# Expert gate and up products with the weights as the stationary operand

**Profile.** One profiled execution on the slowest core, in us unless ns is written; L12 is line 12 of the kernel. 1 busy time (PEld: TensorE's weight loads), 2 busy tenths in 40 slices (PEclk: granted clock), 3 DMA queues, 4 the chain that ended last, 5 costly groups with the idle time before them and its releaser, 6 DMA issues.

```text
span 3091.2 us, 50675 instructions
## 1 busy us (share of the span) xinstructions
PE 2967.5 (96%) x20078; PEld 2510.9 (81%) x20078; DVE 2168.7 (70%) x2406; ACT 1418.1 (46%) x1627; POOL 332.7 (11%) x449
## 2 busy tenths in 40 slices
PE   5999999999999999999999998699999999999997
PEld 4899999989999999999999998466666666666665
DVE  5777776656666666574244333899999999999997
ACT  3322233333333333333122222477777777777775
POOL 0011110011101111010011111000100000011001
PEclk9999999999999999999999999899999999999998
DMA  9544433464545454453345334899999999999994
GB/s 401 226 144 128 131 121 102 143 231 153 212 163 194 167 205 171 162 203 129 114 162 192 133 119 155 328 374 393 386 375 387 392 394 393 394 392 376 380 409 153
DMA packets 131269, 756.45 MB, mean 245 GB/s; under 512 B 17552, under 2 KB 27840, under 8 KB 56656
## 3 DMA queue, kind: packets, MB, share of 16 engines
q1 hardware_dynamic: 98832, 636.54, 53.7%
q0 software_dynamic: 32272, 117.53, 12.2%
HBM read 686.87 MB, written 60.58 MB: 242 GB/s over the span
## 4 chain that ended last, share of the span: by engine, by line
PE 82%; DMA 7%; DVE 7%; issue 2%; ACT 1%; POOL 0%; DVEq 0%; SPq 0%; POOLq 0%; ACTq 0%
PE pu L1146 23%; PE pu L1153 11%; PE pu L773 10%; PE pu L774 10%; PE pu L775 10%; PE pt L752 2%; PE pt L955 2%; DMA raw<-in_w_ada 2%; DMA blocks<-in_w_in 2%; PE pu L855 2%; PE pu L858 2%; PE pu L857 2%; PE ps L855 1%; PE ps L858 1%; PE ps L857 1%
## 5 line engine op out<-in xcount | busy, mean ns | idle before, releaser
L2313 DVE TENSOR_TENSOR elo<-ering,ehi 128x2048 fp32r<-128x2048 f32 x384 | 871.7, 2287 | 92.1 <-ACT ehi L1550 88.3
L1550 ACT CAST ehi<-ering 128x2048 fp32r<-128x2048 f32 x384 | 731.4, 1912 | 242.2 <-PE pu L1153 242.1
L773 PE MATMUL pu<-hhi,whi 128*128 128x320 f32 x2144 | 679.8, 317 | 5.9 <-DVE hlo L2064 4.3
L775 PE MATMUL pu<-hhi,wlo 128*128 128x320 f32 x2144 | 663.9, 310 | 0.0
L774 PE MATMUL pu<-hlo,whi 128*128 128x320 f32 x2144 | 663.6, 310 | 0.0
L773 PEld LDWEIGHTS pu<-hhi,whi 128*128 128x128 f32 x2144 | 404.0, 188 | 15.1 <-issue 9.3
L774 PEld LDWEIGHTS pu<-hlo,whi 128*128 128x128 f32 x2144 | 404.1, 188 | 1.6
L775 PEld LDWEIGHTS pu<-hhi,wlo 128*128 128x128 f32 x2144 | 403.7, 188 | 0.0
L1146 PE MATMUL pu<-ehi,xhi 128*80 128x512 f32 x1024 | 320.6, 394 | 0.0
L1146 PE MATMUL pu<-ehi,xlo 128*80 128x512 f32 x1024 | 319.3, 393 | 0.0
L1153 PE MATMUL pu<-elo,xhi 128*80 128x512 f32 x1024 | 276.7, 392 | 0.0
(11 more groups left out here) (383 smaller groups left out, 4545.5 us busy)
## 6 DMA issues: line engine op xcount, KB each, us to landing
ering<-in_w_experts SPq DMA_DIRECT2D x384, 1024.0 KB, 9.7
raw<-in_w_ada SPq DMA_DIRECT2D x96, 1024.0 KB, 7.9
blocks<-in_w_in SPq DMA_DIRECT2D x72, 512.0 KB, 4.3
raw<-in_w_in SPq DMA_DIRECT2D x34, 1024.0 KB, 5.0
raw<-in_w_attn_out SPq DMA_DIRECT2D x16, 1024.0 KB, 5.3
raw<-in_w_out SPq DMA_DIRECT2D x16, 1024.0 KB, 4.9
gates_tanh<-th POOLq DMA_DIRECT2D x32, 320.0 KB, 2.4
gl<-gates_tanh POOLq DMA_DIRECT2D x32, 320.0 KB, 3.5
```

The costliest lines, as they stand in the source:

```text
L773: nc.tensor.matmul(o, whi[:, dk, w:w + 128], hi[:, kt, cols], start=kt == 0, stop=False)
L775: last = nc.tensor.matmul(o, wlo[:, dk, w:w + 128], hi[:, kt, cols], start=False, stop=kt == kts - 1)
L1550: nc.scalar.copy(ehi[:, j % AHEAD, :], ering[:, slot, :]).then_inc(ex_hi, 1)
L2313: nc.vector.tensor_tensor(elo[:, j % AHEAD, :], ering[:, slot, :], ehi[:, j % AHEAD, :].bitcast(F32), ALU.subtract).then_inc(ex_lo, 1)
```

**Timings so far.**

| what | value |
|---|---|
| time, median of 3 | 3095.38 us (3093.86 to 3095.62) |
| the profiled execution's own time | 3092.8 us |
| its span in the profile | 3091.2 us |
| TensorE (PE) busy | 2967.5 us (96%) |
| TensorE weight loads (PEld) | 2510.9 us (81%) |
| VectorE (DVE) busy | 2168.7 us (70%) |
| ScalarE (ACT) busy | 1418.1 us (46%) |
| DMA | 756.45 MB, mean 245 GB/s |

**Task.**

```python
# D_MODEL = 2048, D_EXPERT = 1024, N_EXPERTS = 16
def expert_choice_ffn(h, w_r, b_r, w_g, w_u, w_d):
    ...
    gate, idx = lax.top_k(aff.T, cap)
    xe = xt[idx]
    hid = jax.nn.silu(jnp.einsum('ecd,edf->ecf', xe, w_g)) * jnp.einsum('ecd,edf->ecf', xe, w_u)
    ye = jnp.einsum('ecf,efd->ecd', hid, w_d) * gate[..., None].astype(xe.dtype)
    out = jnp.zeros_like(xt).at[idx.reshape(-1)].add(ye.reshape(-1, D_MODEL))
    return out.reshape(shp)
```

**Change tried.** The gate and up products exchange the roles of their operands. Each 128x128 block of the weights is now stationary, and the gathered rows move: with `ehi` as weights the high and low rows lie side by side in `xc` and move together as 160 columns, with `elo` as weights the 80 high columns move. A unit of gate and up so has 16 matmuls of 160 columns and 16 of 80 in place of 12 of 512. The two results (with high and with low rows) lie in neighbouring columns of PSUM; ScalarE copies the first, VectorE adds the second. `hid` comes out with its features on the partitions, so the four transposes after each half are gone; ScalarE and VectorE split it directly. The routing gate, which belongs to a token, is applied to the down product's result instead. The down product keeps its form, but its sums lie in other PSUM banks.

```diff
--- before.py
+++ after.py
@@ -251,9 +251,8 @@
     idx_all, o = at("idx_all", [SLOTS, NE], U32, o)
     xe, o = at("xe", [SLOTS, ROW], F32, o)
     ysl, o = at("ysl", [SLOTS, D], F32, o)
-    hid, o = at("hid", [SLOTS, 512], F32, o)
-    xhi, o = at("xhi", [128, KT, SLOTS], F32R, o)
-    xlo, o = at("xlo", [128, KT, SLOTS], F32R, o)
+    hid, o = at("hid", [128, 2, 4, SLOTS], F32, o)
+    xc, o = at("xc", [128, KT, 2, SLOTS], F32R, o)
     fsq, _ = at("fsq", [128, 2, 1024], F32, o - 2 * KT * SLOTS * 4)
     fsv, _ = at("fsv", [128, 2, 1024], F32, X0 + 11 * UNIT * 4)
     hthi, o = at("hthi", [128, FT, SLOTS], F32R, o)
@@ -344,6 +343,7 @@
     hid_silu, hid_done = sem("hid_silu"), sem("hid_done")
     y_made, y_free, y_added = sem("y_made"), sem("y_free"), sem("y_added")
     y_last, fin_scaledp = sem("y_last"), sem("fin_scaledp")
+    hid_part, hid_sum = cst_mm, rows_turned
     hot_made, last_mm, last_sum, fin_sqv = attn_lo, post_tr, mix_lo, ln_lo
     last_hi, last_lo = attn_hi, h_lo
     st_mm, sp_hi, sp_lo = sem("st_mm"), sem("sp_hi"), sem("sp_lo")
@@ -413,6 +413,21 @@
         lo, hi = max(0, j - 1), min(NL // 128, j + 2)
         return lo, hi
 
+
+    def sums_at(h, c, t, parts):
+
+        at_ = SLOTS * (2 * t if t < 3 else 2 * c)
+        return (pu[:, 2 + h, :] if t == 3 else (pt if h else pu)[:, c, :])[:, at_:at_ + parts * SLOTS]
+
+    def sums_of(h):
+
+        main = (pt if h else pu)[:, 0:2, 0:6 * SLOTS].rearrange("p c (t x s) -> p c t x s", t=3, x=2)
+        rest = pu[:, 2 + h, 0:4 * SLOTS].rearrange("p (c t x s) -> p c t x s", c=2, t=1, x=2)
+        return (slice(3, 4), rest), (slice(0, 3), main)
+
+    def sums_y(h):
+
+        return (pt if h else pu)[0:SLOTS, 0:2, :]
 
     def unit_of(j, following):
 
@@ -712,7 +727,7 @@
         pool.dma_start(steps64[:, :], a["iota"]).then_inc(rt_loaded, 16)
         for e in range(NE):
             if e + 1 < NE:
-                pool.wait_ge(psu_mm, 4 + TURNS * e)
+                pool.wait_ge(psu_mm, 4 + 4 * e)
                 gather(e + 1)
             if e:
                 pool.wait_ge(y_added, 16 * e)
@@ -1114,14 +1129,6 @@
                                            ident[0:SLOTS, 0:SLOTS])
             last.then_inc(psu_mm, 1)
 
-        def hid_turn(made, turn, bank):
-            pe.wait_ge(hid_done, made)
-            pe.wait_ge(psu_lo, turn + 1)
-            for k in range(4):
-                last = nc.tensor.transpose(ps[:, bank, SLOTS * k:SLOTS * k + SLOTS], hid[:, 128 * k:128 * k + 128],
-                                           ident[0:SLOTS, 0:SLOTS])
-            last.then_inc(psu_mm, 1)
-
         def expert(e, following):
             for j in range(EU):
                 if j in (0, 8):
@@ -1130,6 +1137,8 @@
                     pe.wait_ge(psu_lo, TURNS * e + (3 + j // 2))
                 if j == 16:
                     pe.wait_ge(psu_lo, TURNS * e + 7)
+                if j == (18 if following else 20):
+                    pe.wait_ge(hid_sum, 4 * e + 5)
                 if j == (20 if following else 18):
                     pe.wait_ge(psu_lo, TURNS * e + 8)
                 pe.wait_ge(ex_hi, e * EU + (j + 1))
@@ -1137,26 +1146,35 @@
                 h = n // 8 if n < 16 else 2 + (n - 16) // 4
                 kts = KT if h < 2 else FT
                 k0 = 2 * (n % 8 if h < 2 else n % 4)
-                xh, xl = (xhi, xlo) if h < 2 else (hthi, htlo)
-                for b in range(2):
-                    k = k0 + b
-                    for left in (xh, xl):
+                if h < 2:
+                    columns = [(b, c, t) for b in range(2) for c in range(2) for t in range(4)]
+                    for b, c, t in columns:
+                        w = 1024 * b + 512 * c + 128 * t
+                        nc.tensor.matmul(sums_at(h, c, t, 2), ehi[:, j % AHEAD, w:w + 128],
+                                         xc[:, k0 + b, :, :].rearrange("p x s -> p (x s)"),
+                                         start=k0 + b == 0 and (t == 0 or c == 0 and t == 3), stop=False,
+                                         skip_group_check=True)
+                    pe.wait_ge(ex_lo, e * EU + (j + 1))
+                    for b, c, t in columns:
+                        w = 1024 * b + 512 * c + 128 * t
+                        last = nc.tensor.matmul(sums_at(h, c, t, 1), elo[:, j % AHEAD, w:w + 128], xc[:, k0 + b, 0, :],
+                                                start=False, stop=k0 + b == kts - 1, skip_group_check=True)
+                else:
+                    for b in range(2):
+                        k = k0 + b
+                        for left in (hthi, htlo):
+                            for c in range(2):
+                                w = 1024 * b + 512 * c
+                                nc.tensor.matmul(sums_y(h - 2)[:, c, :], left[:, k, :], ehi[:, j % AHEAD, w:w + 512],
+                                                 start=k == 0 and left is hthi, stop=False)
+                    pe.wait_ge(ex_lo, e * EU + (j + 1))
+                    for b in range(2):
+                        k = k0 + b
                         for c in range(2):
                             w = 1024 * b + 512 * c
-                            nc.tensor.matmul(pu[0:SLOTS, 2 * (h % 2) + c, :], left[:, k, :], ehi[:, j % AHEAD, w:w + 512],
-                                             start=k == 0 and left is xh, stop=False)
-                pe.wait_ge(ex_lo, e * EU + (j + 1))
-                for b in range(2):
-                    k = k0 + b
-                    for c in range(2):
-                        w = 1024 * b + 512 * c
-                        last = nc.tensor.matmul(pu[0:SLOTS, 2 * (h % 2) + c, :], xh[:, k, :], elo[:, j % AHEAD, w:w + 512],
-                                                start=False, stop=k == kts - 1)
+                            last = nc.tensor.matmul(sums_y(h - 2)[:, c, :], hthi[:, k, :], elo[:, j % AHEAD, w:w + 512],
+                                                    start=False, stop=k == kts - 1)
                 last.then_inc(ex_mm, 1)
-                if j == 9:
-                    hid_turn(2 * e + 1, TURNS * e + 4, 0)
-                if j == (17 if following else 16):
-                    hid_turn(2 * e + 2, TURNS * e + 5, 1)
                 if following and 18 <= j < 22:
                     slots_turn(j - 18, 4 * e + (j - 18 + 5), TURNS * e + (j - 12), j % 2)
 
@@ -1549,34 +1567,44 @@
             act.wait_ge(slot_loaded[slot], 32 * e + (16 * (j // ERING + 1) + used_slot(slot)))
             nc.scalar.copy(ehi[:, j % AHEAD, :], ering[:, slot, :]).then_inc(ex_hi, 1)
 
-        def turned_hi(dst, turn, bank):
+        def turned_hi(g, turn):
             act.wait_ge(psu_mm, turn + 1)
-            nc.scalar.copy(dst, ps[:, bank, 0:4 * SLOTS].rearrange("p (k s) -> p k s", k=4)).then_inc(psu_hi, 1)
+            nc.scalar.copy(xc[:, 4 * g:4 * g + 4, 0, :],
+                           ps[:, g % 2, 0:4 * SLOTS].rearrange("p (k s) -> p k s", k=4)).then_inc(psu_hi, 1)
 
         def silu(e, h):
+            act.wait_ge(hid_sum, 4 * e + (2 * h + 3))
+            nc.scalar.activation(hid[:, 0, :, :], hid[:, 0, :, :], ACT.Silu).then_inc(hid_silu, 1)
+
+        def partial(e, h):
             act.wait_ge(ex_mm, e * EU + 8 * (h + 1))
-            nc.scalar.activation(hid[:, :], pu[0:SLOTS, 2 * h, :], ACT.Silu).then_inc(hid_silu, 1)
+            act.wait_ge(psu_lo, TURNS * e + (7 if h else 2))
+            for tiles, sums in sums_of(h):
+                nc.scalar.copy(hid[:, :, tiles, :], sums[:, :, :, 0, :]).then_inc(hid_part, 1)
+
+        def hid_hi(e, h):
+            act.wait_ge(hid_done, 2 * e + (h + 1))
+            nc.scalar.copy(hthi[:, 4 * h:4 * h + 4, :], hid[:, 0, :, :]).then_inc(psu_hi, 1)
 
         act.wait_ge(dense_mm, ON_MM + ON)
         for j in range(AHEAD):
             unit_hi(0, j)
         for g in range(4):
-            turned_hi(xhi[:, 4 * g:4 * g + 4, :], g, g % 2)
+            turned_hi(g, g)
 
         def expert(e, following):
             for j in range(EU):
                 if j in (7, 15):
-                    silu(e, j // 8)
-                if j == (18 if following else 16):
-                    turned_hi(hthi[:, 4:8, :], TURNS * e + 5, 1)
+                    partial(e, j // 8)
+                if j in (8, 16):
+                    silu(e, j // 8 - 1)
+                if j in (9, 17):
+                    hid_hi(e, j // 8 - 1)
                 if following or j + AHEAD < EU:
                     act.wait_ge(ex_mm, e * EU + (j + 1))
                     unit_hi(e, j + AHEAD)
-                if j == 10:
-                    turned_hi(hthi[:, 0:4, :], TURNS * e + 4, 0)
                 if following and 18 <= j < 22:
-                    g = j - 18
-                    turned_hi(xhi[:, 4 * g:4 * g + 4, :], TURNS * e + (6 + g), g % 2)
+                    turned_hi(j - 18, 4 * e + (j - 14))
 
         def tile_root(g):
             act.wait_ge(fin_c, 5 * FAST + 7 * g + 3)
@@ -2313,9 +2341,16 @@
```

(42 more changed lines are left out.)

**After the run.** The edit cost 8.3% of the run time.

The changed kernel takes 3352.98 us (median of 4 runs, 3350.16 to 3354.08) against 3094.62 us for the kernel before (3093.86 to 3095.62): a ratio of 1.0833, 95% interval 1.0815 to 1.0852, or 258 us more. The forecast was 3288 us with a range of 3235 to 3375.

The account below looks back on a forecast made before the run. TensorE was taken to bound the expert stage: slower gate and up units +200 us, removed transposes -9 us, a few us for waits, about +193 us in sum, so 3288 us, 8 times in 10 between 3235 and 3375.

Parts of the forecast that it names:

- the removed transposes give back 9 us: Expert stage: the four transposes of hid after a unit, 0.29 us each time, go away; 32 x 0.29 = 9 us saved.
- other work costs nothing: Expert stage: adds, copies and silu in the new layout fall on ScalarE and VectorE, which gain idle time; counted as nothing.
- The main cause: Gate and up units: 32 loads of 128 columns at 0.111 us set the rate; 3.55 us instead of 2.77, +200 us.
- every unit was counted at the full clock: Expert stage: TensorE busy for all 200 us at the full clock; all 16 units of 16 experts taken at 3.55 us.
- Waits at the halves: Expert stage, at the halves: the next half starts in other banks, so only a few us are allowed for waits.
- The other side: Gate and up units: loads hide wholly, units fall well under 2.77 us, VectorE and DMA pace, near 3050 us; faster 0.07.
- The other case: Gate and up units: short fp32r matmuls run several passes, unit over 6 us, kernel about 4050 us; one chance in ten.

**Why the prediction was right in its way and short in its size.**

The forecast said: TensorE sets the pace of the expert stage, 32 products behind 128-column weight loads take its unit from 2.77 to 3.55 us, the removed transposes give back 9 us, other work costs nothing, so the kernel goes from 3095 to 3288 us. It came out at 3353, slower as forecast and inside the range of 3235 to 3375, but 65 us above the likeliest value. The range held it by its width: nothing in it had been set aside for the term that was missing.

**The main cause, a weight load for every 80 or 160 moving columns, was named and sized correctly.** Before, 12 loads of 80 columns per unit hid behind 512 moving columns each (0.231 us). With the roles exchanged there are 32 loads of 128 columns behind at most 160 moving ones, and the load sets the rate: 0.112 us from start to start. The attention's products had given 0.111. A unit took 3.57 us where 3.55 was forecast, and an expert 80.41 instead of 68.09 us, 197 us over 16 experts against a forecast of 193. With only 64 of each 128 weight columns loaded, and the same matmuls and moving columns, the kernel took 3054 us, 299 less, and the distances fell to 0.073 and 0.058 us; 243 of the 299 us are the shorter experts, most of the rest is the clock in the first expert, told below. With 80 moving columns instead of 160 behind the full loads the distance was 0.112 us while the clock was full. So the load is shown to be the cause, and not the columns or a fixed cost of each matmul.

The Trainium skill, in TensorE: Matmul & The Clock Gate, section LDWEIGHTS, gives a weight load a time of about its number of columns over 1.2, in ns, whatever its rows. An estimate from that is 107 ns for 128 columns. The trace agrees at the full clock, where products behind such a load start 0.109 to 0.114 us apart, and shows twice as much, 0.213 us, at the low one.

**The step that failed: every unit was counted at the full clock.** The rows at hand were from the middle of the stage. But TensorE comes into the stage at a granted clock of 0.50, after it has waited for the routing (busy 0.3 of the 20 us from 1930 to 1950, at 0.50). In the kernel before, 512-column products bring it back to 1.00 within about 3 us. The new products of 160 and 80 columns, each behind a 128-column load, do not: TensorE was busy 10 of every 10 us and the clock stayed at 0.50 for 109 us, until the down stage. That costs 16 x 3.25 = 52 us. With twelve extra products of 512 columns ahead of the stage the clock was full from the first unit, and the kernel took 3306 us, 47 less. This is the term that the sum lacked, and most of the 65 us; the rest are the units, 6 us above the forecast of 191 for them, and the waits told below, some 5 us above what was allowed.

The same page of the Trainium skill, section What's actually happening, says that the clock is throttled by default and that TensorE's activity releases it. The traces agree for the 512-column products, and for products of 160 and 80 columns behind 64-column loads, which went from 0.50 to 1.00 within some 10 us of the start of the stage. They do not for the same products behind 128-column loads: there a TensorE that was busy by the profile for 109 us did not release it.

**Waits at the halves were sized too small.** A few us had been allowed for them, about 2 in the sum. In the fifteen looped experts the longer chain to the split of hid (copy, sum, silu, product, high part, low part) is hidden: 16 gate and up units of 3.57 us, 8 down units of 2.77 and four transposes make up the 80.4 us of an expert. In the last expert the down products have no other half of the output to work on first: TensorE stood 4.8 us, and behind the wait its clock was low, which made the next unit 2.2 us longer. That is 7 us. This was read from the trace, not tried.

**The other side did not come.** The case for a faster kernel was that loads hide. The run with half-width loads shows about where it would have ended: 3054 us, with VectorE busy 196 of 200 us and DMA at 400 GB/s, so loads that hide were worth some 40 us. The other case, several passes for products this short, is refuted by the 0.073 us of 160 columns. The 4050 us named for it were reached all the same, by a kernel with fewer moving columns (4084 us), and for another reason: its clock.

**What to carry to other kernels.**

Count the weight loads before exchanging operands. Products behind a load of 128 columns started 0.109 to 0.114 us apart here with 160 or 80 moving columns, so the load sets the rate there. Behind 320 moving columns it hides, as the dense stage of the kernel before shows (0.147 us from start to start):

```profile
1000.29 0.31 PE L773 MATMUL pu<-hhi,whi 128*128 128x320 f32 x1
1000.44 0.31 PE L774 MATMUL pu<-hlo,whi 128*128 128x320 f32 x1
```

Then ask at what clock a stage is entered, and whether its own products raise it: here twelve wide products ahead of it, 3.9 us of them, gave back 47 us. And a change that makes TensorE's products shorter can lose more than it saves: 80 moving columns in place of 160 cost 731 us, through the clock.

**What the runs showed of the hardware.**

- Three streams of products, TensorE busy without a gap in each. Of 512 columns: the clock rose from 0.50 within 3 to 5 us (1958.4 to about 1961 us before, 2066.4 to about 2071.5 after) and stayed at 1.00. Of 160 and 80 columns in turn, behind 128-column loads: it stayed at 1.00 through sixteen units (57 us) once it was there, but did not rise from 0.50 in 109 us. Of 80 columns, all but the first eight products of each half, behind the same loads: it fell from 1.00 to 0.50 within the first two units (2223.97 to about 2229.4 us). So with the second stream the clock stays where the stream found it. What the chip counts is not shown by these runs.
- With 64-column loads and products of 160 and 80 columns the clock did rise: 0.62 in the mean from 1960 to 1970 us, 1.00 from 1970 to 1980.
- The distance between products behind a 128-column load doubles with the low clock, from 0.112 to 0.213 us, so the load slows down with the array.
